# A MoE encoder layer on one core: x loaded a second time as columns, the front's small loads moved to SyncE's queue

## The chip, the cores and the metric

The kernel runs on one core of a Trainium2 chip. The metric is the device time of one execution in microseconds; lower is better. All data are float32.

## The reference, cut to what matters

One layer of an encoder for 256 tokens of 1,024 channels, then a final norm. In the reference:

```python
h = rmsnorm(x, norm1_g[l])
z = h @ w_in[l]                      # q, k, v of A; latents c_q, c_kv, k_rope of B; gates of A and B
o_a = dilated_mixture(qa, ka, va)
o_b = mla(c_q, c_kv, k_rope, q_a_norm_g[l], kv_a_norm_g[l], w_uq[l], w_uk[l], w_uv[l])
merged = gate_a * (o_a @ w_a_out[l]) + gate_b * (o_b @ w_b_out[l])
x = x + merged @ w_o[l]
h2 = rmsnorm(x, norm2_g[l])
x = x + moe(h2, ...)                 # 32 experts, the top 4 of each token
```

with `rmsnorm(x, g) = x * rsqrt(mean(x*x) + 1e-5) * g`, the mean taken over the channels of a token. `mla` applies the same norm to c_q (256 wide) and c_kv (128 wide) before it uses them. The expert weights, 12 MB for each of 32 experts, are nearly all that is read.

## The kernel before, in words

**Two stages.** The front (norm, attention A and B, gates, output projections, router) reads its weights in 27 slots of 1 MB or less. The expert stage goes through the 32 experts one after the other, 12 slots of 1 MB each. All weights pass through one `ring` of 24 slots in SBUF. SyncE issues every weight load (line 350 for the front, lines 362 and 393 for the experts) in one fixed order, and before a slot is loaded again it waits on the counter `freed`, which TensorE raises when it has used a slot. The front's slots turn in the first 16 places; the upper 8 hold the front's intermediate tensors (`xrow`, `qmT`, `kT`, `probs` and so on), which are views of the ring. The first 24 expert slots are loaded as those places come free; the refills of used expert slots begin with `fine_load(1, 0)`, which waits for the first expert slot to be used.

**The beginning.** TensorE contracts over partitions, so it needs h with channels on partitions (`hT`, eight k-tiles of 128 channels x 256 tokens). The rows of x come in two tiles of 128 tokens (line 343). For each tile t:
- ScalarE squares and sums the first 512 channels (line 512), VectorE the others (line 716), VectorE adds both with epsilon (line 720), GpSimd raises to -0.5 (line 444), and VectorE scales the row tile into `xs` (line 723).
- TensorE transposes the eight 128x128 blocks of `xs` into PSUM (line 1039, which waits for the identity `ident` and for `xs_ready`).

VectorE and ScalarE take hT out of PSUM and multiply by `norm1_g`, which then lies along partitions (lines 727 and 520). Then TensorE does the latent projection (line 1051: for each of eight k, two matmuls of 416 columns, which the compiler emits as two instructions each; the weights are slots 0 and 1 of the front, four k in each), then q and k of mixer A (line 1061, 128 instructions). After that it waits for `cn_ready`, the normed latents, transposes them (line 1070) and goes on with v (line 1116), the heads of A, the projections of B, the heads of B interleaved with the gates (line 1172), and the output projections (lines 1186 and 1249).

**The latents' norm.** ScalarE squares the latents in PSUM (lines 535 and 536), VectorE forms the means (lines 731 and 732), GpSimd the power (line 449), VectorE scales into `cn` (lines 738 and 739). GpSimd rotates the rope key (from line 460 on) and prepares the score biases of the heads (lines 483 and 486).

**Small loads.** The norm weights come as columns, one word at a time (line 345 on SyncE for `norm1_g`, 1,024 words; lines 524 to 526 on ScalarE's queue). ScalarE's queue also issues the identity (line 508), the tables of constants (lines 527 to 529) and the router's weights and bias (lines 530 and 531), between its own computations. The table `const` is 228 words a partition wide.

**What orders the work.** Nothing is planned at run time: each engine has a hand-written order, and semaphores hold it to the others. The working area `work` holds hT in the front and the experts' activations later; `view("a", ...)` is the upper part of the ring where first `xs` and later `qmT` lie. GpSimd clears `qmT` (line 447) once the transposes are done.

## Time and profile before

| | |
|---|---|
| runs | median 1134.76 us of 3 (1134.4 to 1135.06) |
| profiled execution, its own time | 1134.09 us |
| its span | 1132.3 us |
| TensorE busy | 1091.9 us, 96% |
| VectorE, ScalarE, GpSimd busy | 223.8, 125.4, 30.3 us |
| read from HBM | 433.14 MB |
| mean granted TensorE clock | 0.991 |

Times in the rows are microseconds from the start of the span. The time of an execution is some 1.8 us longer than its span. PE is TensorE's matmul, PEld its weight load, DVE is VectorE, ACT ScalarE, POOL GpSimd; SPq and ACTq are the queues in which SyncE and ScalarE issue transfers. A fp32 matmul call appears as two instructions. The chain of waits is followed back from the last instruction, at each step to what released it or to the instruction before it on its engine.

### The profile page before, as it was taken

What the parts mean: (1) busy time and instruction counts of PE and PEld (TensorE: products, weight loads), DVE (VectorE), ACT (ScalarE), POOL (GpSimd) and SP (SyncE); (2) the same over time, 40 slices, a digit from 0 to 9 for tenths busy, and PEclk for the clock granted to TensorE, in tenths of its full rate; (3) what the DMA queues carried; (4) which work ended last, traced back from release to release, by engine and by line L of the source; (5) the groups of instructions that cost most, each with busy time, mean ns of one, the idle gap of its engine ahead of it and who ended that gap; (6) DMA issues with size and microseconds to landing.
All of it is one profiled execution on the core that took longest, in us unless ns stands there. A gap on an engine that the chain in (4) does not pass through costs nothing.

```text
span 1132.3 us, 12526 instructions
## 1 busy us (share of the span) xinstructions
PE 1091.9 (96%) x5278; PEld 482.5 (43%) x5279; DVE 223.8 (20%) x549; ACT 125.4 (11%) x271; POOL 30.3 (3%) x43
## 2 busy tenths in 40 slices
PE   7999999999999999999999999999999999999996
PEld 5858887443333333333333333333333333333332
DVE  1264213331111111111111121111111111111112
ACT  1053111210000000000000010000000000000001
POOL 1250000000000000000000000000000000000000
PEclk9999999999999999999999999999999999999999
DMA  9934366399999999999999999999999999999995
GB/s 362 411 144 168 130 222 233 144 396 421 432 432 432 429 431 433 431 432 433 432 431 431 435 428 429 439 428 429 438 428 431 435 429 431 434 429 431 417 421 232
DMA packets 31484, 434.61 MB, mean 384 GB/s; under 512 B 6944, under 2 KB 7200, under 8 KB 9440
## 3 DMA queue, kind: packets, MB, share of 16 engines
q1 hardware_dynamic: 26960, 430.33, 90.1%
q10 hardware_dynamic: 4496, 3.87, 1.1%
q8 instruction: 22, 0.36, 0.1%
q14 instruction: 6, 0.05, 0.0%
HBM read 433.14 MB, written 1.05 MB: 383 GB/s over the span
## 4 chain that ended last, share of the span: by engine, by line
PE 65%; DMA 32%; DVE 1%; ACT 1%; issue 0%; POOL 0%; DVEq 0%; SPq 0%; POOLq 0%
DMA ring<-in_up 32%; PE ps L1352 26%; PE ps L1366 11%; PE ps L1172 5%; PE ps L1300 3%; PE ps L1374 3%; PE ps L1186 2%; PE ps L1249 2%; PE ps L1061 2%; PE ps L1361 2%; PE ps L1116 1%; PE ps L1080 1%; PE ps L1051 1%; PE ps L1336 1%; PE ps L1330 1%; PE ps L1089 1%
## 5 line engine op out<-in xcount | busy, mean ns | idle before, releaser
L1352 PE MATMUL ps<-ring,work 128*64 128x512 f32 x2048 | 470.7, 605 | 20.2 <-DMA ring<-in_up 20.2
L1352 PEld LDWEIGHTS ps<-ring,work 128*64 128x64 f32 x2048 | 141.8, 138 | 317.8 <-issue 283.8
L1366 PE MATMUL ps<-ring,work 128*64 128x512 f32 x1024 | 226.8, 595 | 1.6 <-DVE work L977 1.6
L918 DVE TENSOR_SCALAR work<-ps 128x512 f32<-128x512 f32 x32 | 22.1, 691 | 698.1 <-PE ps L1352 698.1
L1366 PEld LDWEIGHTS ps<-ring,work 128*64 128x64 f32 x1024 | 70.6, 137 | 133.7 <-issue 128.0
L1300 PEld LDWEIGHTS ps<-work 128*128 128x128 f32 x512 | 61.8, 191 | 24.0 <-issue 22.7
L1300 PE MATMUL ps<-work 128*128 128x128 f32 x512 | 70.3, 281 | 0.5 <-DVE work L904 0.5
L1374 PE MATMUL ps<-work 64*128 64x512 f32 x264 | 65.6, 615 | 0.7 <-ACT work L658 0.7
L1172 PE MATMUL ps<-work,ring 128*128 128x256 f32 x256 | 56.6, 379 | 0.0
L631 ACT ACTIVATE work<-ps 128x256 f32<-128x256 f32 x33 | 12.7, 383 | 355.5 <-PE ps L1336 355.5
L1172 PEld LDWEIGHTS ps<-work,ring 128*128 128x128 f32 x256 | 48.5, 190 | 6.6
L658 ACT ACTIVATE work<-ps 128x512 f32<-128x512 f32 x32 | 19.1, 597 | 212.0 <-PE ps L1366 212.0
L1374 PEld LDWEIGHTS ps<-work 64*128 64x128 f32 x264 | 22.7, 186 | 43.1 <-issue 41.5
L653 ACT ACTIVATE work<-work 128x512 f32<-128x512 f32 x32 | 20.2, 630 | 163.6 <-DVE work L915 163.6
L1361 PE MATMUL ps<-work 32*64 32x512 f32 x256 | 34.8, 613 | 0.0
L635 ACT ACTIVATE work<-ps 128x512 f32<-128x512 f32 x31 | 18.5, 597 | 93.5 <-PE ps L1300 93.5
L1249 PE MATMUL ps<-ring 128*128 128x512 f32 x64 | 28.5, 595 | 0.0
L1186 PE MATMUL ps<-ring 128*128 128x256 f32 x128 | 28.1, 380 | 0.0
L500 POOL TENSOR_TENSOR sums<-sums,eps 128x1 f32<-128x1 f32 x4 | 2.2, 552 | 956.9 <-DVE sums L847 956.9
L1061 PE MATMUL ps<-work,ring 128*128 128x256 f32 x128 | 27.8, 379 | 0.0
L977 DVE COPY work<-ps 128x512 f32<-128x512 f32 x32 | 22.1, 691 | 26.6 <-PE ps L1330 26.6
L1061 PEld LDWEIGHTS ps<-work,ring 128*128 128x128 f32 x128 | 24.3, 190 | 3.6 <-issue 0.3
(157 smaller groups left out, 520.9 us busy)
## 6 DMA issues: line engine op xcount, KB each, us to landing
ring<-in_up SPq DMA_DIRECT2D x52, 4096.0 KB, 45.2
...
ring<-in_down SPq DMA_DIRECT2D x24, 1024.0 KB, 10.6
...
```

What stands on the lines that cost most here:

```text
L653: act.activation(sig, gate_c, ACT.Sigmoid, scale=ALPHA).then_inc(sig_ready, 1)
L918: return dve.tensor_scalar(up_c, ps[:, UP, :], LIMIT, -LIMIT, ALU.min, ALU.max)
L977: dve.tensor_copy(actT, ps[:, MIX, :]).then_inc(actT_ready, 1)
L1061: last = pe.matmul(ps[:, c // 2, c % 2 * SEQ:(c % 2 + 1) * SEQ], w[:, k % 2, c * P:(c + 1) * P], hT[:, k, :], start=k == 0 and c % 2 == 0, ...
L1172: last = pe.matmul(ps[:, 6 + g % 2, c * SEQ:(c + 1) * SEQ], w[:, k, c * P:(c + 1) * P], hT[:, k, :], start=k == 0, stop=k == KT - 1)
L1186: last = pe.matmul(ps[:, d % 4, m * SEQ:(m + 1) * SEQ], w[:, c, d % 4 * P:(d % 4 + 1) * P], oT[:, 4 * m + c, :], start=c == 0, stop=c == 3)
L1249: return pe.matmul(ps[:, 4 + 2 * t + n, :], gateT[:, k, t * P:(t + 1) * P], w[:, k % 2, n * BANK:(n + 1) * BANK], start=k == 0, stop=k == ...
L1300: return pe.matmul(ps[:, bank, q * 2 * CAP:(q + 1) * 2 * CAP], h2[:, t, k * P:(k + 1) * P], pick[:, t, :], start=first, stop=last, skip_gr ...
L1352: last = pe.matmul(ps[n * CAP:(n + 1) * CAP, bank, :], x, w[bank - GATE][:, n * BANK:(n + 1) * BANK], start=k == 0, stop=k == KT - 1, skip ...
L1361: pe.matmul(ps[n * CAP:(n + 1) * CAP, bank, :], expert_row[rows, b, :], up_bias[rows, :], start=False, stop=False, skip_group_check=True)
L1366: last = pe.matmul(ps[n * CAP:(n + 1) * CAP, Y, :], lhs(actT, k), w[:, n * BANK:(n + 1) * BANK], start=k == 0, stop=k == KT - 1, skip_grou ...
L1374: return pe.matmul(ps[:, n, :], gatedT[rows, b, t, :], y_e[rows, :], start=False, stop=False, skip_group_check=True)
```

## The change

The host packs a second copy of x by columns (`pack_columns`): for each partition 20 words with the norm weights as columns, then the eight k-tiles of x transposed. SyncE loads this array straight into the working area, where hT lies, in three pieces (`x_part`: 532, 512 and 1,024 words a partition). The first latent slot is loaded in two halves between them. Then follow the rows of x, the constants, the second latent slot, and the rest of the front's slots with the small loads between them at fixed places. ScalarE issues no transfer at the beginning any more.

VectorE multiplies each k-tile by `norm1_g` in place, and TensorE runs the latent projection on x times g, without the norm's factor per token. The factor is found from the rows of x as before, on other scratch space. Ahead of k = 7 TensorE multiplies a matrix of ones by a diagonal matrix of the factors, which gives them as a row on all partitions of PSUM bank 6; VectorE multiplies hT by it, two k-tiles at a time (`hT_normed`), for q, k and everything after. The latents' norm takes the factor into account with a few more small VectorE steps. The transposes of `xs` and the copies out of PSUM are gone. Because the working area starts with the 20 words of norm weights, all its tiles lie 80 bytes further on. Hunks that only declare semaphores, rename `g2_col`'s wait or list the inputs are left out here.

```diff
@@ -61,6 +61,7 @@
+COLS = 20
@@ -128,6 +129,17 @@
+def pack_columns(x, *norms):
+    packed = np.zeros((P, COLS + KT * SEQ), np.float32)
+    at = 0
+    for g in norms:
+        packed[:, at:at + len(g) // P] = g.reshape(-1, P).T
+        at += len(g) // P
+    packed[:, COLS:] = x.T.reshape(KT, P, SEQ).transpose(1, 0, 2).reshape(P, -1)
+    return packed
@@ -135,7 +147,7 @@
-def build(nc, x, norm1_g, q_a_norm_g, kv_a_norm_g, norm2_g, w_router, b_router, b_gate_up, b_down, final_g,
+def build(nc, x, x_cols, norm2_g, w_router, b_router, b_gate_up, b_down, final_g,
@@ -150,13 +162,9 @@
-        work = sb("work", [P, 7040])
+        work = sb("work", [P, COLS + 7040])
...
-        g1 = sb("g1", [P, KT])
-        gq = sb("gq", [P, Q_RANK // P])
-        gkv = sb("gkv", [P, 1])
-        g2_col = sb("g2_col", [P, KT])
@@ -184,13 +192,17 @@
-            return shaped(work[:, at:at + int(np.prod(shape))], *shape)
+            return shaped(work[:, COLS + at:COLS + at + int(np.prod(shape))], *shape)
+        g1, gq, gkv, g2_col = (work[:, a:z] for a, z in ((0, 8), (8, 10), (10, 11), (11, 19)))
...
-        xs = view("a", 0, TT, D)
+        squared = view("a", 0, TT, D)
+        diag = view("a", 3072, TT, P)
+        all_ones = view("a", 3328, P)
...
@@ -339,15 +352,33 @@
                     front.append((ring[:, n % LATE, 0:w], front_rows[:, n, 0:w]))
+            def x_part(n):
+                a, z = ((0, COLS + 2 * SEQ), (COLS + 2 * SEQ, COLS + 4 * SEQ), (COLS + 4 * SEQ, COLS + 8 * SEQ))[n]
+                sp.dma_start(work[:, a:z], x_cols[:, a:z]).then_inc(s_xT[n], 16)
+            x_part(0)
+            dst, src = front[0]
+            sp.dma_start(dst[:, 0:2 * LATENT], src[:, 0:2 * LATENT]).then_inc(s_half, 16)
+            x_part(1)
+            sp.dma_start(dst[:, 2 * LATENT:], src[:, 2 * LATENT:]).then_inc(loaded[0], 16)
+            x_part(2)
             for t in range(TT):
                 sp.dma_start(xrow[:, t:t + 1, :], x_rows[:, t:t + 1, :]).then_inc(s_x[t], 16)
-            with nc.allow_non_contiguous_dma(reason="norm weights as columns, 1k words"):
-                sp.dma_start(g1[:, :], norm1_g[0].rearrange("(k p) -> p k", p=P)).then_inc(s_g1, 16)
+            sp.dma_start(const[:, :], table[:, 0:fixed_width]).then_inc(s_ident, 16)
             for n, (dst, src) in enumerate(front):
+                if n == 0:
+                    continue
                 if n >= LATE:
...
                 sp.dma_start(dst, src).then_inc(loaded[n % LATE], 16)
+                if n == FIRST["qk"]:
+                    sp.dma_start(tables, table[:, fixed_width:front_width]).then_inc(s_const, 16)
+                if n == FIRST["qk"] + 3:
+                    sp.dma_start(bias_tables, table[:, front_width:table_width]).then_inc(s_tab, 16)
+                if n == FIRST["gates"] + 2:
+                    sp.dma_start(router_w, w_router[0].rearrange("(k p) e -> p k e", p=P)).then_inc(s_mid, 16)
+                    sp.dma_start(router_b, b_router[0:1, :].to_broadcast([P, E])).then_inc(s_mid, 16)
@@ -437,13 +468,13 @@
             pool.memset(eps[:, :], -0.5).then_inc(zeroed, 1)
+            pool.memset(all_ones, 1.0).then_inc(ones_set, 1)
...
-            pool.wait_ge(hT_ps, 4)
             pool.memset(qmT, 0.0).then_inc(cleared, 1)
@@ -468,7 +499,7 @@
-            pool.wait_ge(s_const, 32)
+            pool.wait_ge(s_const, 16)
@@ -505,31 +536,13 @@
-            act.dma_start(ident, table[:, 0:P]).then_inc(s_ident, 16)
+            act.wait_ge(zeroed, 1)
+            act.activation(warm[:, 0:1], eps[:, 0:1], ACT.Square)
...
-                act.activation(scrap[:, t, 0:BANK], xrow[:, t, 0:BANK], ACT.Square, scale=D ** -0.5,
+                act.activation(squared[:, t, 0:BANK], xrow[:, t, 0:BANK], ACT.Square, scale=D ** -0.5,
...
-            act.wait_ge(s_g1, 16)
-            act.wait_ge(squares, TT)
-            for j in (2, 3):
-                act.wait_ge(hT_ps, j + 1)
-                for k in range(2):
-                    last = act.activation(hT[:, 2 * j + k, :], ps[:, j, k * SEQ:(k + 1) * SEQ], ACT.Copy,
-                                          scale=g1[:, 2 * j + k:2 * j + k + 1])
-                last.then_inc(hT_a, 1)
-            with nc.allow_non_contiguous_dma(reason="norm weights as columns, 1.4k words"):
-                act.dma_start(gq[:, :], q_a_norm_g[0].rearrange("(k p) -> p k", p=P)).then_inc(s_small, 16)
-                act.dma_start(gkv[:, :], kv_a_norm_g[0].rearrange("(k p) -> p k", p=P)).then_inc(s_small, 16)
-                act.dma_start(g2_col[:, :], norm2_g[0].rearrange("(k p) -> p k", p=P)).then_inc(s_g2c, 16)
-            act.dma_start(tables, table[:, fixed_width:front_width]).then_inc(s_const, 16)
-            act.dma_start(const[:, P:fixed_width], table[:, P:fixed_width]).then_inc(s_const, 16)
-            act.dma_start(bias_tables, table[:, front_width:table_width]).then_inc(s_tab, 16)
-            act.dma_start(router_w, w_router[0].rearrange("(k p) e -> p k e", p=P)).then_inc(s_mid, 16)
-            act.dma_start(router_b, b_router[0:1, :].to_broadcast([P, E])).then_inc(s_mid, 16)
@@ -537,7 +550,6 @@
             act.wait_ge(freed, through("qk"))
-            act.wait_ge(hT_ps, 4)
             for j in range(2):
@@ -711,29 +723,44 @@
+            for k in range(KT):
+                if k in (0, 2, 4):
+                    dve.wait_ge(s_xT[k // 2], 16)
+                dve.tensor_scalar(hT[:, k, :], hT[:, k, :], g1[:, k:k + 1], None, ALU.mult).then_inc(hT_ready, 1)
+            dve.wait_ge(s_ident, 16)
             for t in range(TT):
                 dve.wait_ge(s_x[t], 16)
-                stepped(dve.tensor_tensor_reduce(scrap[:, t, BANK:D], xrow[:, t, BANK:D], xrow[:, t, BANK:D], 1.0 / D, 0.0,
+                stepped(dve.tensor_tensor_reduce(squared[:, t, BANK:D], xrow[:, t, BANK:D], xrow[:, t, BANK:D], 1.0 / D, 0.0,
                                                  ALU.mult, ALU.add, sums[:, 13 + 2 * t:14 + 2 * t]))
...
                                          in1=sums[:, 13 + 2 * t:14 + 2 * t], op0=ALU.add, op1=ALU.add).then_inc(ms, 1)
+            for t in range(TT):
                 dve.wait_ge(power, t + 1)
-                dve.tensor_scalar(xs[:, t, :], xrow[:, t, :], sums[:, 2 + t:3 + t], None, ALU.mult).then_inc(xs_ready, 1)
-            dve.wait_ge(s_g1, 16)
-            for j in (0, 1):
-                dve.wait_ge(hT_ps, j + 1)
-                dve.tensor_tensor(hT[:, 2 * j:2 * j + 2, :], ps[:, j, :].rearrange("p (a b) -> p a b", a=2),
-                                  g1[:, 2 * j:2 * j + 2].unsqueeze(2).to_broadcast([P, 2, SEQ]), ALU.mult).then_inc(hT_v, 1)
+                dve.tensor_scalar(diag[:, t, :], ident, sums[:, 2 + t:3 + t], None, ALU.mult).then_inc(diag_ready, 1)
+            dve.wait_ge(row_ready, 1)
+            for j in range(4):
+                dve.wait_ge(*((hT_read, 1), (freed, 1), (hT_read, 2), (freed, 2))[j])
+                dve.tensor_tensor(hT[:, 2 * j:2 * j + 2, :], hT[:, 2 * j:2 * j + 2, :], ps[:, 6, 0:SEQ].unsqueeze(1).to_broadcast([P, 2, SEQ]),
+                                  ALU.mult).then_inc(hT_normed, 1)
             dve.wait_ge(lat_sq, TT)
-            stepped(dve.tensor_scalar(sums[:, 8:10], sums[:, 4:6], 1.0 / Q_RANK, EPS, ALU.mult, ALU.add))
-            dve.tensor_scalar(sums[:, 10:12], sums[:, 6:8], 1.0 / KV_RANK, EPS, ALU.mult, ALU.add).then_inc(ms, 1)
+            stepped(dve.tensor_tensor(sums[:, 12:14], sums[:, 2:4], sums[:, 2:4], ALU.mult))
+            step_wait()
+            dve.scalar_tensor_tensor(out=sums[:, 8:10], in0=sums[:, 4:6], scalar=1.0 / Q_RANK, in1=sums[:, 12:14], op0=ALU.mult, op1=ALU.mult)
+            stepped(dve.scalar_tensor_tensor(out=sums[:, 10:12], in0=sums[:, 6:8], scalar=1.0 / KV_RANK, in1=sums[:, 12:14], op0=ALU.mult, op1=ALU.mult))
+            step_wait()
+            dve.tensor_scalar(sums[:, 8:12], sums[:, 8:12], EPS, None, ALU.add).then_inc(ms, 1)
             for t in range(TT):
-                last = dve.tensor_copy(kr[:, t, :], ps[:, 4 + t, Q_RANK + KV_RANK:LATENT])
+                last = dve.tensor_scalar(kr[:, t, :], ps[:, 4 + t, Q_RANK + KV_RANK:LATENT], sums[:, 2 + t:3 + t], None, ALU.mult)
             last.then_inc(kr_ready, 1)
             dve.wait_ge(power, 3)
+            stepped(dve.tensor_tensor(sums[:, 8:12].rearrange("p (a t) -> p a t", a=2), sums[:, 8:12].rearrange("p (a t) -> p a t", a=2),
+                                      sums[:, 2:4].unsqueeze(1).to_broadcast([P, 2, TT]), ALU.mult))
+            step_wait()
             for t in range(TT):
@@ -747,11 +774,10 @@
-            dve.wait_ge(s_small, 32)
             dve.wait_ge(cT_ps, 1)
             dve.tensor_tensor(cT[:, 0:2, :], ps[:, 4, :].rearrange("p (a b) -> p a b", a=2),
-                              gq[:, :].unsqueeze(2).to_broadcast([P, 2, SEQ]), ALU.mult)
-            dve.tensor_scalar(cT[:, 2, :], ps[:, 5, 0:SEQ], gkv[:, 0:1], None, ALU.mult).then_inc(cT_ready, 1)
+                              gq.unsqueeze(2).to_broadcast([P, 2, SEQ]), ALU.mult)
+            dve.tensor_scalar(cT[:, 2, :], ps[:, 5, 0:SEQ], gkv, None, ALU.mult).then_inc(cT_ready, 1)
...
@@ -1032,23 +1057,24 @@
-            pe.wait_ge(s_ident, 16)
-            for t in range(TT):
-                pe.wait_ge(xs_ready, t + 1)
-                for k in range(KT):
-                    last = pe.transpose(ps[:, k // 2, k % 2 * SEQ + t * P:k % 2 * SEQ + (t + 1) * P], xs[:, t, k * P:(k + 1) * P], ident)
-                    if t == TT - 1 and k % 2:
-                        last.then_inc(hT_ps, 1)
             for k in range(KT):
-                if k % 2 == 0:
-                    pe.wait_ge((hT_v, hT_a)[k // 4], k // 2 % 2 + 1)
-                if k % 4 == 0:
+                pe.wait_ge(hT_ready, k + 1)
+                if k == 0:
+                    pe.wait_ge(s_half, 16)
+                if k in (2, 4):
                     arrived(FIRST["latent"] + k // 4)
                 w = slot(FIRST["latent"] + k // 4, 4, LATENT)
+                if k == 7:
+                    pe.wait_ge(ones_set, 1)
+                    for t in range(TT):
+                        pe.wait_ge(diag_ready, t + 1)
+                        last = pe.matmul(ps[:, 6, t * P:(t + 1) * P], all_ones, diag[:, t, :], start=True, stop=True)
+                    last.then_inc(row_ready, 1)
                 for t in range(TT):
                     last = pe.matmul(ps[:, 4 + t, 0:LATENT], hT[:, k, t * P:(t + 1) * P], w[:, k % 4, :], start=k == 0, stop=k == KT - 1)
+                if k % 4 == 1:
+                    last.then_inc(hT_read, 1)
                 if k == 3:
@@ -1056,6 +1082,7 @@
                     arrived(FIRST["qk"] + k // 2)
+                    pe.wait_ge(hT_normed, k // 2 + 1)
                 w = slot(FIRST["qk"] + k // 2, 2, 2 * AW)
@@ -1063,6 +1090,7 @@
+            pe.wait_ge(s_ident, 16)
             pe.wait_ge(cn_ready, 1)
...
@@ -1494,7 +1522,9 @@
-    given = {name: np.ascontiguousarray(inputs[name]) for name in INPUTS}
+    given = {"x": np.ascontiguousarray(inputs["x"])}
+    given["x_cols"] = pack_columns(*(np.asarray(inputs[name])[0] for name in ("x", "norm1_g", "q_a_norm_g", "kv_a_norm_g", "norm2_g")))
+    given.update({name: np.ascontiguousarray(inputs[name]) for name in INPUTS[1:]})
```

## Rows read from the trace of the kernel before

**Rows 1.** Stretches: busy us and instructions of each engine, granted clock, DMA share, GB/s.

```profile
core 0: us, PE busy (x) PEld busy (x) DVE busy (x) ACT busy (x) POOL busy (x), PEclk, DMA share, GB/s
...
200.00:215.00 15.00, 15.00 (x58) 7.22 (x57) 3.19 (x11) 1.93 (x5) 0.56 (x1) 1.00 0.00 0
...
235.00:255.00 20.00, 20.00 (x106) 7.69 (x104) 5.42 (x15) 1.99 (x4) 0.00 (x0) 1.00 1.00 406
255.00:650.00 395.00, 394.87 (x1972) 146.38 (x1970) 62.18 (x140) 31.89 (x58) 0.00 (x0) 1.00 1.01 431
650.00:1106.00 456.00, 434.69 (x2110) 158.25 (x2106) 71.06 (x160) 34.39 (x63) 0.00 (x0) 0.98 1.00 430
```

**Rows 2.** Timeline of SyncE's queue: start, duration, line, count.

```profile
234.77 14.55 SPq L362 DMA_DIRECT2D ring<-in_up  x8
```

**Rows 3.** Chain of waits in the expert stage: start, us, what.

```profile
287.08 10.30 PE ps L1352 x48
...
313.85 10.30 PE ps L1352 x48
...
1078.77 27.29 DMA ring<-in_up
...
1106.10 1.94 PE ps L1352 x8
```

**Rows 4.** Waits of PE, 0 to 232 us: total, times, longest.

```profile
PE ps L1039 <- DVE ring L723: 7.3, 2, 7.1
```

**Rows 5.** Chain of waits at the beginning.

```profile
0.72 3.74 DMA ring<-in_x
...
9.25 1.97 PE ps L1039 x8
11.22 12.44 PE ps L1051 x32
23.66 27.63 PE ps L1061 x128
51.28 0.66 PE ps L1070 x6
```

**Rows 6.** Lines 343 and 350, first two transfers each: issue, and time to landing.

```profile
L343 SPq DMA_DIRECT2D ring<-in_x x2: 378/399/420, 0.7 to 1.2; - x2
...
DMA to landing us min/median/max: 3.7/4.2/4.7
...
L350 SPq DMA_DIRECT2D ring<-in_front x2: 441/510/580, 2.1 to 2.7; - x2
...
DMA to landing us min/median/max: 6.7/7.5/8.2
```

**Rows 7.** Timeline of VectorE, GpSimd and ScalarE's queue: start, us, what.

```profile
6.22 0.75 DVE L723 TENSOR_SCALAR ring<-ring,sums 128x1024 f32<-128x1024 f32 x1 [0.73 <-POOL sums L444]
...
10.04 1.29 DVE L727 TENSOR_TENSOR work<-ps,g 128x512 f32<-128x512 f32 x2 [0.85 <-PE ps L1039]
...
24.96 3.69 ACTq L531 DMA_DIRECT2D work<-in_b_router  x1
...
30.08 0.17 DVE L731 TENSOR_SCALAR sums<-sums 128x2 f32<-128x2 f32 x1 [18.74 <-ACT ring L536]
...
44.37 0.32 POOL L460 TENSOR_TENSOR ring<-ring,work 128x64 f32<-128x64 f32 x1 [12.96 <-DMA const<-in_table]
```

**Rows 8.** Timeline of the latent projection's weight loads.

```profile
13.10 0.33 PEld L1051 LDWEIGHTS ps<-ring,work 128*128 128x128 f32 x1 [0.36 <-issue]
13.72 0.19 PEld L1051 LDWEIGHTS ps<-ring,work 128*128 128x128 f32 x1 [0.29 <-issue]
14.07 0.19 PEld L1051 LDWEIGHTS ps<-ring,work 128*128 128x128 f32 x1 [0.16 <-issue]
```

**Rows 9.** Chain of waits, four transposes of 128x128 at full clock.

```profile
67.40 0.44 PE ps L1089 x4
```

**Rows 10.** DMA issues: KB, us from issue to landing.

```profile
work<-in_w_router ACTq DMA_DIRECT2D x1, 128.0 KB, 36.3
```

16 lines of the change are left out of this document (8 added, 8 removed).

## The prediction, made before the changed kernel was run

> **What bounds the kernel now.** I read the table of stretches first. Between 255 and 1106 us the DMA share stands at 1.00 to 1.01 and 430 to 431 GB/s, and in the later part TensorE is no longer busy all the time (434.69 of 456 us) [rows 1]. So the expert stage is set by the weight stream. Between 200 and 215 us, just ahead of it, the queues move 0 GB/s while TensorE is busy all the time [rows 1]: there SyncE has nothing left to load, because no slot of the ring is free. The front is therefore set by TensorE, and the stream starts when TensorE lets it. In SyncE's queue the first refill of a used expert slot goes out at 234.77 us [rows 2]; the chain of waits ends its last transfer at 1106.06 (1078.77 + 27.29) and TensorE goes on at 1106.10 [rows 3]. That is 871.3 us for the 30 experts that are refilled, 29.04 us each, while TensorE needs 313.85 - 287.08 = 26.8 us for one where nothing holds it [rows 3]. Behind 1106 come 26.2 us of tail. Both pieces hang on the first refill, and that on TensorE's progress in the front: **what is saved in the front moves the whole rest, one to one**, as long as TensorE is not held there by something else. It hardly is: its largest wait in the first 232 us is 7.3 us, nearly all of it at the very beginning, for the normalised rows [rows 4].
>
> That beginning is where the change works. Rows of x land at 4.46; squares, mean, power and scaling follow, twice; the second half of the transposes starts at 9.25, the latent projection at 11.22, and the q and k projection at 23.66 [rows 5]. From 23.66 on, the changed kernel gives TensorE the same work as before up to a few waits, so I compute one number: when q and k start.
>
> **When the first latent matmul can start.** The new order on SyncE is: x columns 0 and 1 with the norms (532 words a partition, 0.272 MB), the first half of the latent slot (0.426), x columns 2 and 3 (0.262), the second half (0.426), x columns 4 to 7 (0.524), the rows of x (twice 0.524), the constants (228 words, 0.117), the second latent slot (0.852). The running sums in MB are 0.272, 0.698, 0.960, 1.386, 1.910, 2.434, 2.959, 3.076 and 3.928. For the rate I take the two latent slots of before: issued at 2.1 and 2.7, landed 6.7 and 8.2 us later, so at 8.8 and 10.9, 0.852 MB in 2.1 us, 406 GB/s [rows 6]. For the anchor I take the first row tile: 0.524 MB, with 0.066 MB of the identity beside it, landed at 4.46 [rows 5]. A piece then lands at 4.46 + (sum - 0.590)/0.406: the first half slot at 4.73, the next pieces at 5.37, 6.42 and 7.71, the rows of x at 9.00 and 10.29, the constants at 10.58, the second latent slot at 12.7. The first x piece lands near 3.7 and needs one VectorE multiplication; a 512-wide one took 0.65 us [rows 7], so 4.3 at the latest, and the half slot at 4.73 is what TensorE waits for. I put its start at 4.9.
>
> The unknown is whether a small piece costs time of its own. Below: nothing, since a shorter transfer sits in the queue behind the one before it. Above: the second row tile landed at 1.2 + 4.7 = 5.9, 1.4 us after the first for 0.524 MB that the rate prices at 1.29 [rows 6], so 0.13 us a piece, and with eight pieces ahead the second latent slot would come at 13.7. I take 12.7 and keep 13.7 for the range.
>
> **How long the latent projection takes.** It has 32 matmul instructions. Their weight loads start 0.62 us apart up to 13.72 and 0.35 us apart from there on [rows 8]: the first ones run at 1.2 GHz (0.69 us each, twice 0.35), the rest at 2.4. The chain piece of 12.44 us [rows 5] against 32 x 0.35 = 11.2 leaves 1.24 us, or 3.6 matmuls at the slow pace: the clock rose about 2.5 us after the latent matmuls began and 6.6 us after the first transpose. After the change the transposes are gone, and what comes first are latent matmuls. The bounds:
> - Clock up 2.5 us after the start: 3.6 matmuls slow, 12.4 x 0.35 = 4.3, so the first half is through at 11.7 and TensorE waits for the second slot until 12.7 (13.7).
> - Clock up 6.6 us after the start: 9.6 matmuls slow, 6.4 x 0.35 = 2.2, through at 13.7; the slot is there.
>
> In both cases 16 x 0.35 = 5.6 us follow, and the two added matmuls that spread the row factors, four instructions, 0.44 us as for the four of a transposed head [rows 9]. Q and k start at 18.7 (19.7) or at 19.8. Before it was 23.66: **3.9 to 5.0 us earlier; I take 4.3**, since the two cases differ little.
>
> By the Trainium skill's page TensorE: Matmul & The Clock Gate, section Part 4: PE-mode transpose, transposes don't count as busy time for the clock. The trace agrees: 16 of them ran from 7.1 us on and the clock had not risen at 13.1. By that rule the first case holds and the gain is nearer to 5 than to 4.
>
> **What I cost at nothing, and its cover.**
> - The new chain to the row factors. Of before, from the landing of a row tile to the start of the scaling it was 6.22 - 4.46 = 1.76 us [rows 5, 7]. Both tiles and the constants are in at 10.6; two rounds, then two small scalings, give some 14. TensorE asks for it one k-step ahead of the end, near 17. Cover: 3 us.
> - Four VectorE multiplications of hT, 0.65 us each [rows 7]. Only the first stands between the row factors and q and k; four latent matmuls (1.4 us) cover it. The others run beside the 27.63 us of q and k [rows 5].
> - Five added or widened small VectorE steps before cn_ready, some 1.5 us. TensorE asks for it after q and k, at 51.28 before [rows 5]; the latent squares had been collected at 30.08, after ScalarE had sat in its own DMA issues [rows 7]. Those issues leave ScalarE now, so this becomes earlier, not later.
> - GpSimd's clearing of qmT now follows its second power, near 14; its first writer comes after q and k. Its wait for the tables, until 44.37 [rows 7], gets shorter.
> - The small loads on SyncE. The router's and the tables' took up to 36 us to land on ScalarE's queue [rows 10], since all share the same engines; on SyncE they stand ahead of gate slots that TensorE asks for after 110 us. Ahead of the first latent slots stand only the pieces counted above. 1.05 MB more in all, 2.6 us of stream, falls where the queue later runs dry.
> - The working area moves by 80 bytes. If TensorE or VectorE became slower in the expert stage by it, 29.04 - 26.8 = 2.2 us an expert cover it; beyond that it would cost 32 times the excess.
>
> **The sum.** The profiled execution took 1134.09 us (span 1132.3); less 4.3 gives 1129.8. The median of the runs shown is 1134.76, 0.67 above it, and the same step from there gives 1130.5. I predict between them: 1130.1. A measurement can tell this kernel from no change from about 0.2% on, 2.3 us; the step is 0.38%.
>
> **Rivals.**
> 1. *The second latent slot or the clock is late and half of the gain goes*: 1 to 3.4 us remain, 1131 to 1133.5. For it: eight pieces stand ahead of the slot. Against it: at 13.7 it still costs only 1 us. Chance 0.08.
> 2. *Nothing reaches the end, because the stream sets the time from the start*: 1134.1 to 1134.8. This would need a stream without slack in the front; the 0 GB/s stretch speaks against it [rows 1]. The same time comes out if the x columns don't let TensorE start earlier. Chance 0.06.
> 3. *Slower: every small piece costs its own time in the queue.* The place is the wait for the second latent slot. The price from the nearest row: the 4 KB of norm weights sit between the second row tile (5.9) and the first latent slot (8.8), 2.9 us where 2.1 are due, so 0.8 us. Eight pieces of that put the slot at 19.1 and q and k at 25.1: 1.5 us later than before, 1135.6. It decides from 0.6 us a piece for any loss, and from 0.9 for one beyond 0.2%. Against it: those 4 KB were 1,024 pieces of four bytes, the new ones are rows of 2 to 4 KB. Chance 0.04.
>
> The Trainium skill's page DMA: Bandwidth & Descriptors, section Anatomy of one DMA, gives each transfer about 2.0 us fixed beside its bytes, and its section Bandwidth asks for 1 MiB a transfer. Paid one after another that would put the slot at 28.7 and the time at 1145. The trace speaks against paying it in turn: two latent slots landed 2.1 us apart, which their bytes explain alone.
>
> **Chances and range.** The forecast (gain 3.5 to 5.1 us, 1129 to 1131.3 by either base) has 0.82, the rivals 0.08, 0.06 and 0.04. Faster by over 0.2%: 0.82 and half of the first rival, 0.86. Within: 0.11, which takes in the third rival's milder prices; slower: 0.03. The range takes the larger gain with a little of the bases' spread, 1128.5, and reaches into the first rival, 1132.4.
>
> **What would show it.** In the changed profile the first latent matmul starts near 4.9, q and k start between 18.7 and 19.8, the second latent slot lands near 12.7, TensorE has no wait over 1.5 us behind that up to the experts, the first refill goes out near 230.5 and the last transfer ends near 1101.8. Wrong would be: a slot landing after 15, a clock that stays low beyond 12 us, a wait for hT or cn, or an earlier first refill with an unchanged last landing.

## The result, and the profile after

The changed kernel took 1132.16 us (median of 13 runs, 1131.36 to 1133.65), the kernel before, run beside it, 1134.48 (median of 13, 1133.31 to 1136.6). The ratio is 0.9983, with a 95% interval of 0.9975 to 0.999: by it the kernel is 1.9 us faster, between 1.1 and 2.8 (the two medians lie 2.3 us apart). The profiled execution has a span of 1130.3 us against 1132.3. The time lies inside the forecast range, but by the ratio the step is under half of the 4.3 us forecast.

The first table to read is again that of the stretches (columns as in [rows 1]).

```profile
core 0: us, PE busy (x) PEld busy (x) DVE busy (x) ACT busy (x) POOL busy (x), PEclk, DMA share, GB/s
3.00:7.00 4.00, 1.08 (x2) 0.75 (x3) 0.85 (x3) 0.00 (x0) 0.00 (x0) 1.00 0.94 262
...
8.00:12.00 4.00, 4.00 (x11) 2.19 (x10) 1.14 (x4) 0.72 (x2) 0.00 (x0) 1.00 1.04 416
...
235.00:255.00 20.00, 20.00 (x104) 7.71 (x102) 4.88 (x14) 1.61 (x3) 0.00 (x0) 1.00 1.01 403
255.00:650.00 395.00, 395.00 (x1973) 146.51 (x1969) 64.62 (x144) 32.52 (x59) 0.00 (x0) 1.00 1.01 431
650.00:1106.00 456.00, 433.43 (x2109) 157.69 (x2107) 68.69 (x157) 34.11 (x62) 0.00 (x0) 0.98 1.00 430
```

From 235 us on nothing has changed against [rows 1]. The queues still run at 430 to 431 GB/s, and TensorE still has some 23 us of idle time in the last stretch. What is different stands at the beginning: between 3 and 7 us the DMA engines are 94% busy and yet move only 262 GB/s, while from 8 us on they move 416. The kernel before had moved 304 GB/s in these 4 us, so its beginning too had been slower than the 406 GB/s of the prediction.

The chain of waits at the beginning (start, us, what) answers to [rows 5]:

```profile
4.90 9.96 DMA ring<-in_front
...
14.99 4.43 PE ps L1075 x12
19.42 0.45 PE ps L1072 x4
19.87 1.40 PE ps L1075 x4
21.27 27.63 PE ps L1088 x128
48.89 0.66 PE ps L1098 x6
```

Line 1075 is the latent projection, 1072 the row factors, 1088 q and k. The chain no longer begins with x and the norm. It begins with a slot of weights: the second latent slot, issued at 4.90 and landed at 14.86, and TensorE starts at 14.99. Q and k start at 21.27 where they started at 23.66, 2.39 us earlier. TensorE's own timeline shows both things that it lost (in brackets: idle time before, and what ended it):

```profile
5.92 7.44 PE L1075 MATMUL ps<-ring,work 128*128 128x416 f32 x16 [5.92 <-DMA ring<-in_front]
...
14.99 4.43 PE L1075 MATMUL ps<-ring,work 128*128 128x416 f32 x12 [1.64 <-DMA ring<-in_front]
```

The first latent matmul starts at 5.92, when the half slot is in, and between the two slots TensorE stands still for 1.64 us. The first 16 instructions take 7.44 us where 16 x 0.35 = 5.6 would do at the high clock: about five of them ran at 1.2 GHz, at 0.69 us each, and the clock rose some 3.3 us after the start. (The granted clock of these stretches is printed as 1.00 all the same; at the beginning the pace has to be read from the instructions, 0.69 or 0.35 us each.)

Behind that the saving is carried through. SyncE's queue, the chain at the start of an expert, and its last part:

```profile
232.37 14.55 SPq L393 DMA_DIRECT2D ring<-in_up  x8
```

```profile
284.68 10.30 PE ps L1380 x48
...
311.45 10.30 PE ps L1380 x48
...
1104.19 1.87 PE ps L1380 x8
1106.05 1.02 PE ps L1389 x8
```

The first refill goes out 2.40 us earlier than in [rows 2], the first experts start 2.40 us earlier (287.08 and 313.85 in [rows 3]), and the last expert's first matmuls come 1.91 us earlier (1106.10 in [rows 3]). Of 2.39 us saved at q and k, 2.0 reach the end of the span; the others go between 311 and 1104 us, within the refilled experts, where the chain of waits goes by turns through the stream and through TensorE; what takes them is not shown.

### The profile page after: what moved, and what is told of

It is laid out like the page before. It is cut to its first block, busy times and chain, and to the rows that moved or that the text cites. A ratio compares the mean times of both kernels' runs of the same rounds, so it can differ in the third digit from the quotient of the medians.

```text
span 1130.3 us, 12515 instructions
## 1 busy us (share of the span) xinstructions
PE 1088.7 (96%) x5266; PEld 479.8 (42%) x5267; DVE 229.0 (20%) x562; ACT 124.2 (11%) x268; POOL 30.6 (3%) x44
## 4 chain that ended last, share of the span: by engine, by line
PE 66%; DMA 31%; DVE 1%; ACT 1%; SPq 0%; issue 0%; DVEq 0%; POOL 0%
DMA ring<-in_up 30%; PE ps L1380 27%; PE ps L1394 11%; PE ps L1200 5%; PE ps L1328 3%; PE ps L1402 3%; PE ps L1214 2%; PE ps L1277 2%; PE ps L1088 2%; PE ps L1389 2%; PE ps L1144 1%; PE ps L1108 1%; DMA ring<-in_front 1%; PE ps L1364 1%; PE ps L1358 1%; PE ps L1117 1%
## 5 line engine op out<-in xcount | busy, mean ns | idle before, releaser
L643 ACT ACTIVATE work<-ps 128x256 f32<-128x256 f32 x33 | 12.7, 384 | 356.9 <-PE ps L1364 356.9
L665 ACT ACTIVATE work<-work 128x512 f32<-128x512 f32 x32 | 20.2, 630 | 163.4 <-DVE work L940 163.4
## 6 DMA issues: line engine op xcount, KB each, us to landing
ring<-in_down SPq DMA_DIRECT2D x24, 1024.0 KB, 10.7
```

Source lines behind the costliest of these rows:

```text
L665: act.activation(sig, gate_c, ACT.Sigmoid, scale=ALPHA).then_inc(sig_ready, 1)
```

## The experiments

Line numbers in the rows shift by a few where an edit adds lines: the latent projection and q and k stay what their shapes say. Two numbers are read from each profile: when the second latent slot lands, and when q and k start. Ratios are against the kernel before on the same chip; a time without a ratio is that of one execution. The edits are cut to the lines that carry them.

### Which wait is it: x1 to x4

**The changed kernel again.**

> The changed kernel once more, to see how far its start repeats. Both theories (the early pieces are slow because they are short rows; the early pieces are slow because an array is read for the first time) expect the second latent slot at 14.9 us within 0.5, q and k from 21.3 us within 0.5, and a time 0.2% (2.3 us) below the kernel before. If the slot lands anywhere between 12.7 and 15, neither theory is needed and the start is a matter of chance.

Measured: ratio 0.9983 [0.9974, 0.9992]. The slot landed at 14.7, q and k started at 21.07. The result repeats, and so does the late slot.

**The second latent slot ahead of the rows of x.**

```diff
             x_part(2)
+            sp.dma_start(*front[1]).then_inc(loaded[1], 16)
...
             for n, (dst, src) in enumerate(front):
-                if n == 0:
+                if n < 2:
                     continue
```

> The second latent slot is loaded ahead of the rows of x and the constants; nothing else is changed. If the wait for that slot is what ate half of the forecast gain, the slot lands 1.166 MB earlier, at 14.9 - 2.8 = 12.1 us, TensorE no longer waits at the fifth k-step (1.6 us), and the rows of x land 2 us later (14.5). TensorE would ask for the row factors at 17.6, and they are ready between 17.3 and 19.1 because GpSimd's clearing of qmT slows VectorE's second small scaling (1.80 us for 0.29). So q and k start between 19.6 and 21.0: 0.3 to 1.6 us ahead of the changed kernel, 2.6 to 4.0 us (0.23 to 0.35%) ahead of the kernel before. If the slot was not what held TensorE, the time is that of the changed kernel within 0.3 us.

Measured: ratio 0.9981 [0.9972, 0.999]; slot at 11.3, no wait for it. The chain of waits:

```profile
1.16 4.47 DMA ring<-in_front
...
5.76 12.97 PE ps L1076 x28
18.74 0.44 PE ps L1073 x4
19.18 1.40 PE ps L1076 x4
20.58 27.63 PE ps L1089 x128
```

The wait is gone, as expected, but q and k start only 0.7 us earlier than in the changed kernel, and the ratio is not told apart from its 0.9983. 28 instructions take 12.97 us where 28 x 0.35 = 9.8 would do, so eight or nine ran slow and the clock rose about 5.9 us after the start. The 1.64 us of the wait had partly covered for the clock.

**The same, with the row factors earlier.** VectorE's wait for the identity moves behind the squares, and GpSimd clears `qmT` after the last scaling of hT, so that it does not run beside VectorE's.

```diff
+            pool.wait_ge(hT_normed, 4)
             pool.memset(qmT, 0.0).then_inc(cleared, 1)
...
-            dve.wait_ge(s_ident, 16)
             for t in range(TT):
                 dve.wait_ge(s_x[t], 16)
...
+            dve.wait_ge(s_ident, 16)
             for t in range(TT):
                 dve.wait_ge(power, t + 1)
```

> As x2, and in addition VectorE squares the rows before it waits for the constants, and GpSimd clears qmT only after hT is normed. If the row factors are what binds in x2, they come here at 14.5 + 2.2 = 16.7 us plus two scalings of 0.3, ahead of the 17.6 at which TensorE asks. Then q and k start at 19.6, 1.6 us ahead of the changed kernel, and the time is 0.35% (4.0 us) below the kernel before. If the factors don't bind in x2, both have the same time within 0.3 us.

Measured: ratio 0.9977 [0.9968, 0.9986]; slot at 11.8, q and k at 20.62. That is x2 again, so the row factors held nothing up, though in x2 it was close: they were ready at 18.59 and asked for at 18.74. In the changed kernel they were ready at 17.1 and were asked for at 19.42, although VectorE's second scaling took 1.80 us beside GpSimd's clearing, and the first 0.29 ahead of it (in x3, where the clearing comes later, the second took 0.28):

```profile
15.22 1.80 POOL L478 MEMSET ring<- 128x2048 f32 x1
```

```profile
14.78 0.29 DVE L742 TENSOR_SCALAR ring<-const,sums 128x128 f32<-128x128 f32 x1 [0.24 <-POOL sums L476]
15.30 1.80 DVE L742 TENSOR_SCALAR ring<-const,sums 128x128 f32<-128x128 f32 x1 [0.23 <-POOL sums L476]
```

**x's columns and the first slot as one transfer each**, in the changed kernel.

```diff
-            x_part(0)
-            dst, src = front[0]
-            sp.dma_start(dst[:, 0:2 * LATENT], src[:, 0:2 * LATENT]).then_inc(s_half, 16)
-            x_part(1)
-            sp.dma_start(dst[:, 2 * LATENT:], src[:, 2 * LATENT:]).then_inc(loaded[0], 16)
-            x_part(2)
+            sp.dma_start(work[:, 0:COLS + KT * SEQ], x_cols).then_inc(s_xT[0], 16)
+            sp.dma_start(*front[0]).then_inc(loaded[0], 16)
```

> x columns in one transfer and the first latent slot in one, order of the bytes otherwise as in the changed kernel (row lengths 8,272 and 6,656 bytes in place of 2,048 to 4,096). Theory short rows: the early stream reaches 406 GB/s, the second latent slot lands at 12.7 to 13.2, but the first matmul waits for 1.9 MB and starts at 7.7 to 8.2; with the clock up 2.5 to 3.4 us later the projection takes 12.5 us and q and k start at 20.3 to 21.0. Theory first reading: the early stream is as slow as before, slot one lands at 14.9 again, the first matmul starts at 9.5 to 10 and q and k start at 22.3 to 23, so that the time is 0.1 to 1.3 us off the kernel before.

Measured: ratio 0.9993 [0.9984, 1.0002]. The bytes of all five pieces are in at 8.2, where they were in at 9.9, and the second slot lands at 13.3, 1.4 to 1.6 us earlier than with pieces. Its stretch from 3 to 7 us:

```profile
3.00:7.00 4.00, 0.00 (x0) 0.00 (x0) 1.16 (x5) 0.00 (x0) 0.00 (x0) 1.00 1.00 400
```

400 GB/s against 262 for the same bytes cut into five. But TensorE can only start at 8.30, and q and k come at 22.65. So the pieces have a cost, and what they bring in time is little more: the medians of this run and of x1, taken side by side, lie 0.9 us apart, and the intervals of the ratios overlap.

### What the pieces cost: x5, x6, x10, x13 to x16

**The first slot whole, behind the first piece of x** (on top of x3).

```diff
             x_part(0)
-            dst, src = front[0]
-            sp.dma_start(dst[:, 0:2 * LATENT], src[:, 0:2 * LATENT]).then_inc(s_half, 16)
+            sp.dma_start(*front[0]).then_inc(loaded[0], 16)
             x_part(1)
-            sp.dma_start(dst[:, 2 * LATENT:], src[:, 2 * LATENT:]).then_inc(loaded[0], 16)
             x_part(2)
             sp.dma_start(*front[1]).then_inc(loaded[1], 16)
```

> As x3, but the first latent slot comes in one transfer of 6,656-byte rows behind the first x piece, in place of two of 3,328 bytes with an x piece between them. Theory half rows of the slot are what is slow: the slot lands at about 5.8 to 6.2 us, the same as its first half in x3, the later pieces come 1.3 to 1.6 us earlier (second latent slot at 10.2 to 10.5 for 11.8), and q and k start at 20.6 plus or minus what the clock does, since the slot no longer binds. Theory short x pieces, or first reading of an array: the whole slot lands at 6.9 us, the second latent slot still at 11.8, and q and k start 1 us later than in x3.

Measured: 1130.03 us, ratio 0.9964 [0.995, 0.9978]. The whole slot, 832 KB, landed at 5.75. In the changed kernel half of it landed at 5.8. The chain:

```profile
1.15 4.60 DMA ring<-in_front
...
5.89 11.51 PE ps L1073 x28
...
19.25 27.63 PE ps L1086 x128
```

Halving the slot bought nothing. The second slot landed at 10.7 (11.8 in x3, 11.3 in x2 with the same order of loads as x3). Both this and x3 start at 5.9, and 28 instructions took 11.51 us here and 12.87 there: the 1.37 us between their q and k are the clock's, which rose earlier in this profile. How much of the better ratio is the layout's is therefore not separated.

**x's columns whole, the slot in halves** (in the changed kernel).

```diff
-            x_part(0)
+            sp.dma_start(work[:, 0:COLS + KT * SEQ], x_cols).then_inc(s_xT[0], 16)
             dst, src = front[0]
...
-            x_part(1)
...
-            x_part(2)
```

> As the changed kernel, but x columns in one transfer; the first latent slot still in halves. The second latent slot landed at 14.9 us in the changed kernel and at 13.3 in x4 with both whole. Theory half rows of the slot: 14.5 or more here. Theory short x pieces: 13.3 to 13.7. Theory alternation between two arrays: 13.3 to 13.7 as well, so x5 and x6 together tell the first from the other two.

Measured: 1132.22 us; first latent matmul at 7.8, slot at 13.7, q and k at 21.16. Three pieces instead of five: the slot stands between the 13.3 of two pieces and the 14.7 to 14.9 of five.

**No alternation**: the three pieces of x first, then the two halves.

```diff
             x_part(0)
+            x_part(1)
+            x_part(2)
             dst, src = front[0]
             sp.dma_start(dst[:, 0:2 * LATENT], src[:, 0:2 * LATENT]).then_inc(s_half, 16)
-            x_part(1)
             sp.dma_start(dst[:, 2 * LATENT:], src[:, 2 * LATENT:]).then_inc(loaded[0], 16)
-            x_part(2)
```

> The changed kernel with the same five early pieces, but the three of x columns first and the two halves of the slot behind them. Second latent slot: 14.8 to 14.9 us in the changed kernel, 13.3 with two whole pieces (x4), 13.7 with three (x6). If the price is paid for each short piece, 14.6 to 15.0 here. If it is paid for going back and forth between the two arrays, 13.3 to 14.0.

Measured: 1135.34 us, slot at 16.0, q and k at 24.20. My idea that it is the change between two sources that costs is refuted: the same five pieces cost more where they do not alternate. A fixed price for each short piece, which would have put the slot at 14.6 to 15.0, is refuted as well. Most of the time was lost in one place: the second piece of x was in at 4.4 and the third, 0.524 MB, only at 8.0, 3.6 us for what 406 GB/s prices at 1.3.

**Five pieces with long rows**: cut by partitions (32 of x, 64 of the slot, and so on) and not by columns.

```diff
+            for n, (what, a, z) in enumerate((("x", 0, 32), ("w", 0, 64), ("x", 32, 64), ("w", 64, P), ("x", 64, P))):
+                if what == "x":
+                    sp.dma_start(work[a:z, 0:COLS + KT * SEQ], x_cols[a:z, :]).then_inc(s_xT[0], 16)
+                else:
+                    sp.dma_start(dst[a:z], src[a:z]).then_inc(s_half if a == 0 else loaded[0], 16)
```

> Five early pieces as in the changed kernel, with about the same sizes, but cut by partitions, so that every row is long (8,272 and 6,656 bytes). TensorE starts when all five are there. Short rows are the cause: the second latent slot lands at 13.1 to 13.6 us as in x4. The number of pieces is the cause: 14.6 to 15.0 as in the changed kernel. Between the two if both.

Measured: 1139.57 us, slot at 16.8. Two things changed at once, because pieces on 32 or 64 partitions moved at about half the rate:

```profile
3.00:7.00 4.00, 0.00 (x0) 0.00 (x0) 0.00 (x0) 0.00 (x0) 0.00 (x0) 1.00 0.99 218
7.00:10.00 3.00, 0.00 (x0) 0.00 (x0) 0.00 (x0) 0.00 (x0) 0.00 (x0) 1.00 1.05 218
```

The engines are 99 to 105% busy and move 218 GB/s. This says nothing on whether short rows are the cause.

**The same five pieces, each packed by the host without gaps**, so that its rows follow one another in HBM.

```diff
+    first = slots[0]
+    packed[0].reshape(-1)[:P * 4 * LATENT] = np.concatenate([first[:, :2 * LATENT].reshape(-1), first[:, 2 * LATENT:].reshape(-1)])
...
-    return packed
+    cuts = (0, COLS + 2 * SEQ, COLS + 4 * SEQ, COLS + 8 * SEQ)
+    return np.concatenate([packed[:, a:z].reshape(-1) for a, z in zip(cuts, cuts[1:])]).reshape(P, -1)
```

> The changed kernel, but the host packs each of the five early pieces without gaps, so that the rows of a piece follow one another in HBM. Row lengths, order and number of transfers are the same. If the gaps between the rows are what costs (a piece reads 2 to 4 KB of every 8), the second latent slot lands at 12.9 to 13.5 us for 14.4 to 14.9; if the short rows themselves or the number of pieces cost, it stays at 14.4 to 15.0.

Measured: 1130.28 us (the kernel before beside it: 1133.39). The half slot landed at 5.1 (5.8), the second slot at 13.8 (14.9), q and k started at 20.23, and the stretch from 3 to 7 us moved 317 GB/s. The slot lies between the two places expected. That speaks for the gaps as a part of the cost, but not strongly: it is one profile, and the changed kernel was never profiled on this chip.

**x4 and x10 repeated**, since their slots were to be trusted to half a microsecond.

> x4 again: the second latent slot at 13.3 us within 0.3, and q and k between 20.4 and 23 with the clock. If it is 14 or more, one profile of x4 can't carry the reading that whole pieces give 1.6 us back.

Measured: slot at 13.1 (x4: 13.3), 1131.92 us.

> x10 again: the second latent slot at 16.0 us within 0.4. If it is 15 or less, the 16.0 of x10 was a straggler, and consecutive pieces cost no more than alternating ones.

Measured: slot at 16.0 (x10: 16.0), 1136.34 us. The order of the three layouts is firm: 13.1 to 13.3 for two pieces, 14.4 to 14.9 for five alternating ones (with x9 below), 16.0 for five in groups. The difference between the first two is three pieces more: (14.4 - 13.3) / 3 to (14.9 - 13.1) / 3, so 0.4 to 0.6 us for each. The third differs from the first by as many pieces and costs 0.9 to 1.0 us for each, so this is a price of the layout and not of a piece by itself. In x16 too the third piece of x took long, from 4.4 to 8.9 us.

### The clock: x7, x9, x11, x17

**Small matmuls ahead of the first latent one** (on top of x3). Ten of 128 columns, on the matrix of ones, into a PSUM bank that nothing reads:

```diff
+            pe.wait_ge(ones_set, 1)
+            for n in range(10):
+                pe.matmul(ps[:, 7, 0:P], all_ones, all_ones, start=True, stop=True)
             for k in range(KT):
                 pe.wait_ge(hT_ready, k + 1)
```

> As x3, and TensorE does ten small matmuls on the matrix of ones, into a bank that nobody reads, while it waits for the first pieces (from about 1.1 us on). Theory: in x2 and x3 the clock, up only 5.9 us after the first latent matmul, costs 8.5 matmuls x 0.35 = 3 us and is what keeps q and k at 20.6. Then here the latent matmuls run at 0.35 us from the start or nearly so, the second latent slot (11.8) or the row factors (16.7 to 17.5) bind, and q and k start at 18.3 to 19.3; the time is 0.4 to 0.5% below the kernel before. If the dummy matmuls don't raise the clock, q and k stay at 20 to 20.8.

Measured: 1129.05 us, ratio 0.9949 [0.9936, 0.9963]. The small matmuls ran from 1.01 to 5.23 us; the rows of the chain follow them.

```profile
1.01 4.22 PE L1064 MATMUL ps<-ring 128*128 128x128 f32 x20 [1.01 <-POOL ring L472]
```

```profile
5.71 5.83 PE ps L1080 x16
...
11.54 4.43 PE ps L1080 x12
...
17.92 27.63 PE ps L1093 x128
```

16 instructions in 5.83 us is the pace of the high clock from nearly the first one on, and q and k start 2.7 us earlier than in x3. With the slot first, the clock was what held the front.

**The same in the changed kernel**, whose second slot is late.

> The changed kernel with the ten small matmuls of x7 ahead of the latent projection, the order of the loads left alone. Theory: in the changed kernel the second latent slot (14.8 to 14.9 us) is the only bound, and the clock is covered by the wait for it. Then TensorE is through with the first half at 11.5, waits 3.3 us for the slot, and q and k start at 21.0 to 21.3 as without the small matmuls; the time is that of x1 within 0.1%. Rival: the clock itself ate the gain; then q and k start at 18.5 to 19.5 and the time is 0.3% or more below the changed kernel.

Measured: ratio 0.9999 [0.999, 1.0008], q and k at 22.30. The time of the changed kernel was expected, and against its 0.9983 this is a loss. Rows of TensorE's timeline, then two stretches:

```profile
5.88 5.83 PE L1078 MATMUL ps<-ring,work 128*128 128x416 f32 x16 [0.99 <-DMA ring<-in_front]
...
14.49 5.96 PE L1078 MATMUL ps<-ring,work 128*128 128x416 f32 x12 [2.78 <-DMA ring<-in_front]
```

```profile
14.00:14.50 0.50, 0.01 (x1) 0.04 (x1) 0.26 (x2) 0.00 (x0) 0.50 (x2) 0.67 1.09 459
...
15.00:18.00 3.00, 3.00 (x6) 1.45 (x5) 1.59 (x1) 0.00 (x0) 1.51 (x1) 0.57 1.02 412
```

TensorE is through with the first slot at 11.7 and then stands for 2.78 us. The granted clock is down to a mean of 0.67 between 14.0 and 14.5, just ahead of the restart at 14.49, and to 0.57 between 15 and 18, near the lower of its two levels: 12 instructions take 5.96 us and not 4.43. The late slot costs twice here, once as a wait and once because the clock falls during it.

**The first slot whole, and the small matmuls** (x5 and x7 together).

> x5 and x7 together: first slot whole, second slot ahead of the rows, factors early, clock warmed. TensorE is then the only bound from 5.8 us on: 32 matmuls x 0.35 and 0.44 give q and k at 17.5 to 17.9, as in x7 (17.9), so the time is 0.45 to 0.55% below the kernel before and within 0.1% of x7: the whole slot gives nothing more once the second slot comes before 11.5. If the two gains added up (x5 1.4 us, x7 2.7 us), it would be 16.5 and 0.63%.

Measured: 1129.03 us, ratio 0.9953 [0.994, 0.9967], q and k at 17.96. The two do not add, as expected: once the slot is in time and the clock is up, nothing else in the beginning is left but matmuls.

**x14, timed.**

> x14 again, now timed. Second latent slot at 13.8 us within 0.4, q and k at 20.2 within 0.4, 1 us ahead of the changed kernel, so 3.4 us ahead of the kernel before's first profile: the time is 0.2 to 0.35% below the kernel before. If the slot is back at 14.4 or later, the gaps between the rows are not shown to be a cause.

The edit is that of x14.

Measured: 1131.73 us, ratio 0.9978 [0.9966, 0.9989]; the slot landed at 14.1, and q and k started not at the 20.2 of x14 but at 22.16:

```profile
14.20 6.12 PE L1080 MATMUL ps<-ring,work 128*128 128x416 f32 x12 [1.95 <-DMA ring<-in_front]
```

TensorE started at 4.70, 1.2 us earlier than in the changed kernel, and the clock rose 3.4 us later (3.3 there). So it was through with the first slot early and had to wait 1.95 us for the second (0.85 in x14), and then the clock fell, at 15.0 and so 0.8 us after TensorE had started again: 0.50 granted between 15 and 18, 6.12 us for 12 instructions.

```profile
14.50:15.00 0.50, 0.50 (x3) 0.22 (x2) 0.50 (x1) 0.00 (x0) 0.50 (x1) 1.00 0.92 375
15.00:18.00 3.00, 3.00 (x6) 1.57 (x5) 1.24 (x1) 0.00 (x0) 1.17 (x1) 0.50 1.02 418
```

So with the slot behind the rows of x an earlier start of TensorE brings nothing, and packing the pieces alone is not told apart from the changed kernel (0.9983).

### The other side of the comparison: x8, x12

**The small loads alone**: the kernel before with the norm weights packed by the host into one piece and all small loads in SyncE's order; x only as rows.

```diff
-            with nc.allow_non_contiguous_dma(reason="norm weights as columns, 1k words"):
-                sp.dma_start(g1[:, :], norm1_g[0].rearrange("(k p) -> p k", p=P)).then_inc(s_g1, 16)
...
-            act.dma_start(ident, table[:, 0:P]).then_inc(s_ident, 16)
```

> The kernel before with only the other part of the change: norm weights packed by the host and loaded as one piece, all small loads in SyncE's order, none on ScalarE's queue. The transposes and the rows' scaling stay. Since TensorE waited there for the scaled rows and not for any small load, q and k start at 23.7 within 0.4 us and the time is that of the kernel before within 0.1%. The constants now land behind the rows of x at 6.3 us, ahead of the 7.1 at which the first transpose needs the identity. The latent squares start at 23.7 in place of 28.7 and nobody gains by it. If the small loads were worth something of their own, the time would fall by 1 us or more.

Measured: ratio 0.999 [0.9981, 0.9999], 1.1 us faster, between 0.1 and 2.2, where at most 0.1% had been expected. The chain:

```profile
0.72 3.17 DMA ring<-in_x
...
8.69 1.97 PE ps L1036 x8
10.66 11.21 PE ps L1048 x32
```

The rows of x land at 3.9 where they landed at 4.46 [rows 5] and, in x12, at 4.36. ScalarE's identity no longer comes beside them, which is the likely cause. And all 32 latent instructions run at 0.35 us (11.21 / 32), although only transposes stood ahead of them.

**The kernel before again.**

> The kernel before, profiled again, to see what of its 23.66 us is chance. Rows of x at 4.4 to 4.6 us and latents from 11.2 as before; q and k between 22.4 (no slow latent matmul, as in x8) and 24.3 (clock 6.6 us behind the first transpose or later). If x8's start at 21.9 was only chance of the clock, it is 22.4 or less here about as often as not; if it was the small loads, 23.5 or more.

Measured: 1134.62 us; the latent projection starts at 11.11 and takes 11.77 us, q and k start at 22.87. The profiled execution of before, with 12.44 us and 23.66, was one in which the clock had risen late.

### All three together: x18

Packed pieces (x14), the second slot first with the row factors early (x3), and nine small matmuls (x7).

> Early pieces packed without gaps, second latent slot ahead of the rows of x, row factors early, nine small matmuls ahead of the latent projection. First latent matmul at 5.2 us, no wait over 0.3 us for the second slot (11.0), q and k at 17.2 to 17.6, 0.4 ahead of x7 and x11 (17.9); the time is 0.5 to 0.6% below the kernel before. If the row factors bind (rows of x in at 13.5, factors near 15.9 for a need at 15.5), q and k are at 17.6 to 17.9.

Measured: 1128.89 us, ratio 0.9944 [0.993, 0.9957].

```profile
11.19 4.43 PE ps L1085 x12
15.62 0.53 PE ps L1082 x4
16.14 1.40 PE ps L1085 x4
17.54 27.63 PE ps L1098 x128
```

By the ratio 6.4 us faster than before (the medians lie 5.7 us apart), about three times what the change brought, and ahead of the changed kernel by more than both intervals. Against x7 (0.9949) and x11 (0.9953) the packed pieces are not told apart.

### One number behind all of them

| run | q and k start | first refill | difference | ratio |
|---|---|---|---|---|
| before, twice | 23.66, 22.87 | 234.77, 233.99 | 211.11, 211.12 | 1 |
| x4 | 22.65 | 233.75 | 211.10 | 0.9993 |
| x9 | 22.30 | 233.40 | 211.10 | 0.9999 |
| x17 | 22.16 | 233.27 | 211.11 | 0.9978 |
| x8 | 21.87 | 232.96 | 211.09 | 0.999 |
| after | 21.27 | 232.37 | 211.10 | 0.9983 |
| x1 | 21.07 | 233.41 | 212.34 | 0.9983 |
| x2 | 20.58 | 231.69 | 211.11 | 0.9981 |
| x3 | 20.62 | 231.72 | 211.10 | 0.9977 |
| x5 | 19.25 | 230.35 | 211.10 | 0.9964 |
| x11 | 17.96 | 229.07 | 211.11 | 0.9953 |
| x7 | 17.92 | 230.16 | 212.24 | 0.9949 |
| x18 | 17.54 | 229.74 | 212.20 | 0.9944 |

Between q and k and the first refill lie 211.1 us, whatever stands ahead. In x1, x7 and x18 it is 1.1 to 1.2 more, because the clock dipped near the router; in x1 that stretch reads:

```profile
215.00:225.00 10.00, 9.16 (x46) 4.79 (x45) 4.23 (x13) 4.82 (x9) 0.81 (x2) 0.89 0.99 383
```

Each q and k start is that of one profiled execution, in which the clock's rise differs from one execution to the next, while the ratio is over all runs; so the two columns agree to within 1 to 1.5 us and no better (x17, profiled in an execution 1.5 us above its median, is the furthest off).

## Why the prediction was wrong: its steps

- **"What is saved in the front moves the whole rest, one to one."** Right within 0.4 us: 2.39 us at q and k, 2.40 at the first refill, 2.0 at the span's end; the table shows it for the other runs. The last expert's matmuls come at 1104.19 where I had the last transfer ending near 1101.8, since less was saved ahead.
- **"The second latent slot lands at 12.7, 13.7 for the range."** This is the step that failed. It landed at 14.9, 14.7 and 14.4 in three profiles of this layout. The arithmetic behind the five early pieces was right from the moment they were in: the rows of x, the constants and the slot came at the distances forecast (11.1, 12.5, 12.8, 14.9 against 9.0, 10.3, 10.6, 12.7). The 2.1 to 2.2 us were already lost there. The first half slot came at 5.8 (4.73), the other pieces at 6.7, 8.4 and 9.9 (5.37, 6.42, 7.71). I priced a piece at 0 to 0.13 us from a row tile of 4 KB rows behind another, and took one rate, 406 GB/s, from slots that landed at 9 to 11 us. The layouts against each other (x4, x15) give 0.4 to 0.6 us a piece, and with two whole pieces the slot still landed at 13.1 and 13.3, 0.4 to 0.6 us behind the forecast. I did have the row that said more: between the second row tile and the first slot 2.9 us had passed where 2.1 were due, and I set it aside as the work of four-byte pieces. The rival that each piece has its own price came near the cause, with a price of 0.8 us where 0.4 to 0.6 were measured; but the same five pieces in another order cost 0.9 to 1.0 (x10, x16), so a price of its own they do not have. Nor is the late slot alone what kept the time up: with the slot in time (x2, x3) the ratios are 0.9981 and 0.9977, with small matmuls for the clock (x9) 0.9999, and only with both (x7, x11) 0.9949 and 0.9953. While one of the two binds, mending the other shows little.
- **"I put its start at 4.9."** It was 5.92, 1.0 late by the same cause. Q and k missed the forecast by 1.9 us (21.27 against 19.35), and 1.64 of that is the wait for the slot: without it they would start at 5.92 + 7.44 + 4.43 + 0.45 + 1.40 = 19.64. (The late start and the wait don't add up to the 1.9, since the forecast already held time for a wait or for more slow matmuls.)
- **"The clock up 2.5 to 6.6 us after the start."** The bounds held: 3.3 here, 5.1 in x1, 5.9 in x2 and x3. My claim that the two cases differ little held only with a slot at 12.7. With the slot in time the late clock costs up to 2.7 us (x3 against x7), and with the slot late an early clock gives nothing back (x9).
- **"The trace agrees" with the Trainium skill that transposes don't count.** In [rows 8] the clock was low at 13.1, after 4 us with transposes and 1.9 us of latent matmuls; in x8, after the same 16 transposes between 6.55 and 10.66, the high clock was there for the first latent matmul. By the Trainium skill's page TensorE: Matmul & The Clock Gate, section Part 4: PE-mode transpose, the full clock does not engage for transposes, since they do not count as busy time in the same way. So the trace of before agrees with the rule and that of x8 doesn't, and the measurement decides. That the removed transposes had helped to bring the clock up, and that the change so gave away part of its gain, is possible by x8 and not shown.
- **The base.** I started from q and k at 23.66. The same kernel again had 22.87 (x12). 0.8 us of the expected step was luck of that one profile.
- **"The small loads on SyncE" at nothing.** The move does gain something by itself: 1.1 us, between 0.1 and 2.2 (x8), from rows of x that land 0.56 us earlier and, in that profile, from the clock. As the changed kernel no longer waits for the rows of x, this part's gain is not added to the other's. Between x8 and the changed kernel lie 0.8 us (0.999 against 0.9983), less than the intervals: what x as columns adds in this layout is not told from nothing. In x18's layout the kernel lies 5.2 us below x8 (0.9944 against 0.999); how much of that is the columns' alone was not measured.
- **What I costed at nothing with its cover.** The cover held everywhere, one size did not. The row factors were ready at 17.1 and not at some 14: their rows landed 2.1 us late, and the second scaling beside the clearing cost 1.5 us that I had at nothing. They still were ready 2.3 us before they were asked for; no wait of TensorE for hT or `cn` shows behind 21.27; the expert stage has the same 10.30 us pieces with the working area moved.
- **The rivals.** The first came true, with its place and its time: slot late, 1 to 3.4 us remain, 1131 to 1133.5. I had given it 0.08 because a slot at 13.7 would cost only 1 us. The error was to bound the slot's landing from rows of another part of the queue. The 2.0 us fixed for a transfer that I quoted from the Trainium skill's page DMA: Bandwidth & Descriptors, section Anatomy of one DMA, are fitted there on transfers that GpSimd issues, while SyncE issued these; the runs here show nothing of that size paid in turn, as three more pieces cost 1.1 to 1.8 us together.

Between 3 and 7 us the DMA engines were 94% busy, and splitting the transfers had two effects there: TensorE started 2.4 us earlier (5.92 against 8.30 in x4), and the second slot landed 1.6 us later (14.9 against 13.3). The medians of x1 and x4 lie 0.9 us apart in favour of the pieces, with overlapping intervals. Cutting the slot alone (x3 against x5) bought no earlier start. The Trainium skill's page Perfetto Trace Analysis, section DMA Optimizations, says that splitting may let a task complete sooner where the DMA engines are generally idle. By these runs the condition matters.

What stays open is why the short early pieces cost 0.4 to 0.6 us each. Packing without gaps may give back a part of it (slot at 13.8 and 14.1 in x14 and x17, against 14.4 to 14.9 on other chips). That five pieces cost most when grouped by source (x10, x16) is measured but not explained; the run that was to tell short rows from many pieces (x13) failed through its own side effect.
